# First norm modulated in four groups with a chunk-by-chunk first FFN pair, and the last attention stage's splits one stage earlier

### Which function is being tuned?

```python
mod_l = (silu(c) @ ada_w[i] + ada_b[i])        # 9 x 1024 columns; mod_c the same from c_ctx
def modulate(x, g, shift, scale): return rms_norm(x, g) * (1 + scale) + shift
def ffn_half_step(xs, md, k, g, w_in, w_out):
    h = modulate(xs, g, md[3 * k], md[3 * k + 1])
    gate, up = jnp.split(h @ w_in, 2, axis=-1)
    return xs + 0.5 * md[3 * k + 2] * ((silu(gate) * up) @ w_out)
# layer 1's mixer, per head: p = softmax(q k^T), a = p0 - lam * p1, o = rms_norm(a v, sub_g), then o @ w_o
```

### What was edited?

The two-column products of all 16 shift and scale chunks now run on TensorE, in four groups of two chunks each; VectorE's share of them and the sums behind it are gone. The load order is group 0, the first weight pair, group 1, and after the token transposes groups 2 and 3 (8.4 MB in all). The two gate chunks come later, by a load behind the first norm and products behind the second FFN pair. The squares of the tokens are summed on TensorE as they come, not on Pool. The first norm goes by group, latent and context together, and the first pair takes each chunk for gate and up with products of groups 2 and 3 in between. In attention, the split of the first `w_o` pair and of the first two normed heads moves from the last stage into the one ahead; in the last stage output chunks 0 and 1 stand around the first scores, chunk 2 and the spread of head 6 ahead of the values.

```diff
-FIRST_DVE = ((1, 0), (3, 0), (5, 0), (4, 2))
-FIRST_PE = ((0, ADA_CH), (2, ADA_CH), (4, 2))
-ADA_OWN = 2
+GROUPS = DC // 2
+GATE_FIRST = 2 * DC
+GATE_CH = ADA_CH * ADA_FIRST - GATE_FIRST
...
-            first = ada_w[0].rearrange("(k p) (u n) -> p k u n", p=P, n=ADA_COLS)
-            for u in range(ADA_FIRST):
-                sp.dma_start(first_raw[u], first[:, :, u, :]).then_inc(first_in[u], 16)
+            first = ada_w[0].rearrange("(k p) (m n) -> p k m n", p=P, m=N_MOD)
+
+            def load_first(g):
+
+                for m in range(2):
+                    sp.dma_start(first_raw[:, g, :, m, :], first[:, :, m, 2 * g * P:2 * (g + 1) * P]).then_inc(first_in[g], 16)
...
-                        for f in range(2):
+                        for f in range(int(n == 0), 2):
                             in_pair(0, f, False)
                         sp.wait_ge(h_ready[1], DC * (2 * n + 1))
+                        if n == 0:
+                            sp.dma_start(gate_raw[:], first[:, :, 2, 0:GATE_CH * P]).then_inc(gate_in, 16)
                         load_granule(n, 0)
...
+            load_first(0)
+            for ch in range(2):
+                load_unit(ch, 0, wslot(w_raw, ch, DC),
+                          w_in[0, 0].rearrange("(k p) (u n) -> p k u n", p=P, n=P)[:, :, ch * FC, :])
+            load_first(1)
+            sp.wait_ge(xt_done, DC)
+            load_first(2)
+            load_first(3)
             load_ffn(0)
...
-            sum_chunks(0)
+            for s_ in range(2):
+                inv_rms_tokens(0, s_)
...
-                    if not do_a and s < 2:
-                        split_hi(s, PAIR_WO, DC)
-                    if not do_a:
-                        out_hi(s)
+                    if not do_a and s < QT:
+                        out_hi(s + 2)
                 if do_a:
                     if not (isinstance(h, int) and h == HEADS - 1):
                         act.wait_ge(qkv_done, TT * (h + 1))
                         head_w_hi(h + 1)
+                    else:
+                        act.wait_ge(qkv_done, TT * HEADS)
+                        for ch in range(2):
+                            split_hi(ch, PAIR_WO, DC)
+                        for j in range(2):
+                            out_hi(j)
                     if isinstance(h, int) and h == 0:
                         for t in range(QT, TT):
                             square_act(0, t)
+                if not do_a:
+                    out_hi(HEADS - 2)
                 if do_b:
...
+            for j in range(DC):
+                act.wait_ge(x_ready, j + 1)
+                if j >= 2:
+                    act.wait_ge(x_sums, j - 1)
+                act.activation(sq[:, j % 2, :], xT[:, j, :], ACT.Square).then_inc(sq_ready, 1)
             for ch in range(2):
                 split_hi(ch, 0, DC)
-            norm_act(0)
+            for j in range(DC):
+                for s_ in range(2):
+                    norm_hi(0, s_, j)
             ffn_act(0, DC)
...
-                        first = 1
+                        if k:
+                            first_unit((0, 2, 3, 5)[k], b, True)
+                            first = 1
+                        else:
+                            first_pair()
+                            for ch in range(2):
+                                unit(ch, 1, DC, lambda j: h_hi[:, j], lambda j: h_lo[:, j], n)
+                            gate_products()
+                            first = 2
                     for lo, hi, ada in spans(k, q * PART_PAIRS, first, FP, SUM_LAG):
                         with pe.Fori(lo, hi) as f:
                             for ch in range(2):
@@ -1342,7 +1371,7 @@
                             reduce_granule(k, q * PART_PAIRS + FP + m - SUM_LAG)
                     first = k == 0 and q == 0
                     if first:
-                        out_pair(0, beside(k, FP, SUM_LAG), 3)
+                        out_pair(0, beside(k, FP, SUM_LAG), 1)
...
+            def first_products(g, cols=(0, 1)):
+
+                pe.wait_ge(first_in[g], 32)
+                for c_ in cols:
+                    for m in range(2):
+                        at = first_at(g, m) + 2 * c_
+                        for j in range(DC):
+                            last = pe.matmul(pv[:, 2 + g % 2, at:at + 2], first_raw[:, g, j, m, c_ * P:(c_ + 1) * P],
+                                             cs[:, j::DC], start=(j == 0), stop=(j == DC - 1))
+                last.then_inc(first_done, 1)
...
+            def gate_products():
+
+                pe.wait_ge(gate_in, 16)
+                for c_ in range(GATE_CH):
+                    at = 2 * (GATE_FIRST + c_)
                     for j in range(DC):
-                        last = pe.matmul(pv[:, 2, c0:c0 + 2], first_raw[u][:, j, m * P:(m + 1) * P],
-                                         cs[:, j::DC], start=(j == 0), stop=(j == DC - 1))
-                last.then_inc(first_done, 1)
-
-            def first_sums(i):
-
-                u, m0 = FIRST_DVE[i]
-                pe.wait_ge(first_step, DC * (i + 1))
-                for m in range(m0, ADA_CH):
-                    c0 = 2 * (ADA_CH * u + m)
-                    for s_ in range(2):
-                        last = pe.matmul(pv[:, 2, c0 + s_:c0 + s_ + 1], first_acc[:, i, s_, m * P:(m + 1) * P],
-                                         ones[:, 0:1], start=True, stop=True)
-                last.then_inc(first_done, 1)
+                        pe.matmul(pv[:, 2, at:at + 2], gate_raw[:, j, c_ * P:(c_ + 1) * P], cs[:, j::DC],
+                                  start=(j == 0), stop=(j == DC - 1))
+
+            def token_sums(j):
+
+                pe.wait_ge(sq_ready, j + 1)
+                own = j == DC - 1
+                for s_ in range(2):
+                    for t in range(*tiles(0, s_)):
+                        at = TT * own + t
+                        last = pe.matmul(sum_cols(s_)[:, at:at + 1], sq[:, j % 2, t * P:(t + 1) * P], ones[:, 0:1],
+                                         start=(j == 0 and t == tiles(0, s_)[0] or own), stop=(j >= DC - 2), skip_group_check=True)
+                    if own:
+                        last.then_inc(var_done, 1)
+                if not own:
+                    last.then_inc(x_sums, 1)
+
+            def first_pair():
+
+                for ch in range(2):
+                    pe.wait_ge(split_ready[ch], 2)
+                for g in range(GROUPS):
+                    for j in (2 * g, 2 * g + 1):
+                        for s_ in range(2):
+                            pe.wait_ge(h_ready[s_], j + 1)
+                        for ch in range(2):
+                            last = chunk(ch, j, DC, h_hi[:, j], h_lo[:, j], NT)
+                            if j == DC - 1:
+                                last.then_inc(unit_done[ch], 1)
+                    if g + 2 < GROUPS:
+                        first_products(g + 2)
...
+                    if not do_a and s == 0:
+                        out_chunk(0)
                     if do_b and s < QT:
                         score(g, s)
+                    if not do_a and s == 0:
+                        out_chunk(1)
                     if do_b and 1 <= s <= QT:
                         turn_weights(g, s - 1)
-                    if not do_a:
-                        for j in WO_BESIDE[s]:
-                            out_chunk(j)
                 if do_a:
                     project(h, TT - 1, DC // 2, DC)
+                else:
+                    out_chunk(2)
+                    out_spread(h - 2)
                 if do_b:
                     values(g)
-                if do_c:
+                if do_c and do_a:
                     out_spread(h - 2)
                 if do_a:
...
+                if j >= 2:
+                    token_sums(j - 2)
             pe.wait_ge(in_par, N_PAR * 16)
             for t in range(2):
                 last = pe.transpose(pv[:, 3, t * P:(t + 1) * P], pstage[:, t, :], ident[:])
             last.then_inc(par_t, 1)
-            first_sums(0)
-            first_products(1)
-            for s_ in range(2):
-                sums_most(0, s_)
-                sums_last(0, s_)
-            first_sums(1)
-            first_products(2)
+            pe.wait_ge(cs_ready, 1)
+            first_products(0, (0,))
+            token_sums(DC - 2)
+            token_sums(DC - 1)
+            first_products(0, (1,))
             for s_ in range(2):
                 spread(0, s_)
-            first_sums(2)
-            first_sums(3)
+            first_products(1)
...
+            out_chunk(3)
+            out_sums(HEADS - 1)
             out_chunk(4)
-            out_sums(HEADS - 1)
-            out_chunk(5)
-            out_chunk(6)
             out_spread(HEADS - 1)
-            out_chunk(7)
+            for j in range(5, HEADS):
+                out_chunk(j)
...
-                        add_bias(0, ADA_CH * ADA_FIRST, ADA_CH * (ADA_FIRST + FP - 2))
```

(170 more changed lines are left out.)

### What did one profiled run look like?

How to read it: one execution, slowest core, us unless ns; L and a number is a source line. 1 busy time by engine, 2 the same in 40 slices (tenths; PEclk the granted TensorE clock), 3 DMA queues, 4 the chain that set the end, 5 groups by cost and what they waited for, 6 DMA issues and landing times.

```text
span 2604.5 us, 40617 instructions
## 1 busy us (share of the span) xinstructions
PE 2510.9 (96%) x14679; PEld 2223.4 (85%) x14679; DVE 1598.4 (61%) x2500; ACT 874.5 (34%) x1358; POOL 436.7 (17%) x524
## 2 busy tenths in 40 slices
PE   6999999999799999999999999999899988999999
PEld 6888888888788888888889999998889977788887
DVE  6788667224678867883484756574777774433332
ACT  1333223122533322332242433243456553322221
POOL 2022111001212211110100000001477751000000
PEclk6899999999899999999999999999899999899999
DMA  6355543221145544542111222122110101233332
GB/s 222 109 149 157 145 126 105 64 75 39 33 133 150 168 129 129 149 145 67 44 57 57 81 59 79 50 80 65 49 49 24 48 25 57 73 100 94 93 102 87
DMA packets 363902, 238.77 MB, mean 92 GB/s; under 512 B 7633, under 2 KB 362546, under 8 KB 363826
## 3 DMA queue, kind: packets, MB, share of 16 engines
q1 hardware_dynamic: 361984, 237.01, 31.2%
q10 hardware_dynamic: 1842, 0.77, 0.1%
HBM read 235.65 MB, written 2.10 MB: 91 GB/s over the span
## 4 chain that ended last, share of the span: by engine, by line
PE 89%; DVE 5%; issue 2%; ACT 2%; POOL 1%; DMA 0%; SPq 0%; ACTq 0%; DVEq 0%; POOLq 0%
PE pu L1225 62%; PE pu L1373 11%; PE pv L1511 5%; PE pu L1233 3%; PE pu L1548 1%; DVE h_lo L2070 1%; PE pv L1539 1%; PE pu L1529 1%; DVE xn L2062 1%; POOL sqa L632 1%; PE pv L1301 1%; PE pu L1484 1%; DVE mx L2169 1%; PE pu L1635 1%; DVE a L2188 0%
## 5 line engine op out<-in xcount | busy, mean ns | idle before, releaser
L1225 PE MATMUL pu<-h_hi,w_hi 128*128 128x512 f32 x1776 | 506.9, 350 | 1.9 <-DVE w_lo L1757 1.8
L1225 PE MATMUL pu<-h_lo,w_hi 128*128 128x512 f32 x1776 | 506.2, 349 | 0.0
L1225 PE MATMUL pu<-h_hi,w_lo 128*128 128x512 f32 x1776 | 504.9, 348 | 0.0
L1757 DVE TENSOR_TENSOR w_lo<-w_raw,w_hi 128x1024 fp32r<-128x1024 f32 (+3 forms) x228 | 310.5, 1362 | 242.6 <-ACT w_hi L755 234.6
L755 ACT ACTIVATE w_hi<-w_raw 128x1024 fp32r<-128x1024 f32 (+3 forms) x228 | 247.8, 1088 | 574.1 <-PE pu L1225 510.0
L1774 DVE SCALAR_TENSOR_TENSOR ada_acc<-ada_raw,cs,ada_acc 128x384 f32<-128x384 f32 x588 | 337.3, 615 | 10.7 <-DVE ada_acc L1774 1.8
L1225 PEld LDWEIGHTS pu<-h_hi,w_hi 128*128 128x128 f32 x1776 | 284.1, 188 | 48.6 <-DVE w_lo L1757 2.2
L1225 PEld LDWEIGHTS pu<-h_hi,w_lo 128*128 128x128 f32 x1776 | 285.3, 188 | 46.3
L1225 PEld LDWEIGHTS pu<-h_lo,w_hi 128*128 128x128 f32 x1776 | 284.0, 188 | 44.1
L1985 DVE SCALAR_TENSOR_TENSOR xT<-pu,gate,xT 128x512 f32 (+3 forms) x136 | 81.3, 633 | 332.2 <-PE pu L1225 329.1
L684 POOL TENSOR_TENSOR ada_acc<-ada_acc,ada_parts 128x768 f32<-128x768 f32 x84 | 142.3, 1694 | 707.3 <-ACT ada_parts L762 667.0
(11 more groups left out here) (266 smaller groups left out, 4540.2 us busy)
## 6 DMA issues: line engine op xcount, KB each, us to landing
w_raw<-in_ffn_w_in SPq DMA_DIRECT2D x138, 512.0 KB, 3.9
ada_raw<-in_ada_w SPq DMA_DIRECT2D x84, 768.0 KB, 4.7
w_raw<-in_ffn_w_out SPq DMA_DIRECT2D x48, 704.0 KB, 4.6
w_raw<-in_ffn_w_in SPq DMA_DIRECT2D x76, 256.0 KB, 3.0
w_raw<-in_diff_w_qkv SPq DMA_DIRECT2D x24, 512.0 KB, 5.4
first_h<-in_ada_w SPq DMA_DIRECT2D x4, 1536.0 KB, 20.1
w_raw<-in_ffn_w_out SPq DMA_DIRECT2D x16, 384.0 KB, 3.5
w_raw<-in_ffn_w_out SPq DMA_DIRECT2D x16, 320.0 KB, 3.1
```

The source lines that it names most:

```text
L1225: last = pe.matmul(banks(ch, s_), w[:, j, :], r[:, SEG[s_]], start=(j == 0 and i == 0), stop=(j == k - 1 and i == 2))
L1757: dve.tensor_tensor(w_lo[:, ch, 0:k * P], w_raw[:, ch, 0:k * P], w_hi[:, ch, 0:k * P].bitcast(F32), ALU.subtract).then_inc(split_ready[ch], 1)
```

### How fast was the old version?

| what | us |
|---|---|
| median of 3 timed runs | 2604.01 (2602.99 to 2610.74) |
| profiled execution, and its span | 2606.32, 2604.5 |
| TensorE busy / VectorE busy in the span | 2510.9 / 1598.4 |
| granted TensorE clock 40 to 80 us, 90 to 120 us | 0.50, 1.00 |
| one norm step on VectorE, 512 and 256 columns (scale; low part the same) | 0.75, 0.48 |
| successive 512-column matmuls begin, first pair, before and after the clock rises at 82 us | 0.43, 0.23 apart |
| VectorE busy of 2140 to 2160 us (last attention stage), TensorE | 18.98, 14.24 |
| power of the latent tokens' variance on Pool; spread of both on TensorE | 1.02; 2.91 |

### What was predicted before the run?

The prediction took TensorE's waits for data and VectorE to bound the start, and VectorE the last attention stage. About 20 us net from the start and 6 us from attention were to give 2578 us, range 2568 to 2591.

### What happened to the run time?

The kernel now needs 0.74% more time.

The kernel became slower: 2627.89 us (median of four, 2617.91 to 2629.23) against 2604.86 us before (median of four too), ratio 1.0074 with a 95% interval of 1.006 to 1.0087, which is 16 to 23 us. The profiled execution took 2617.91 us and is the fastest of the four, so its trace shows 11.6 us of the loss (span 2616.1 against 2604.5).

What follows compares the result with a forecast made beforehand.

Steps and rivals of the forecast that it cites:

- the size of a product: In the start, shift and scale products: 0.22 us each, 7 us for group 0's 32, later product groups 5 to 7 us.
- The two gate chunks: Gate products, moved out of the start, count against the gain with 2.3 us.
- the sums: In the start, group 0's products, the sums and the spread (2.9 us) end near 33 us, group 1's products near 40.
- the pair was to end near 72 us: First FFN pair: four groups at 4 to 8 us, two product groups between; end near 72 instead of 97.65 us.
- VectorE was freed: In the start, VectorE without its shares splits the weights (2.35 us) and norms group 0 (about 5 us) by then.
- The load of group 0: In the start, tokens and group 0, 5.2 MB at about 300 GB/s, are in at about 22 us.
- The exposed split: Gate and up of the first pair end together, so the next weight split is exposed: about 2.6 us lost.
- The way to slower that the prediction named: Start: shorter pieces and gate load halve the transfer rate, groups land some 25 us later: 2613 us; slower 0.03.
- The attention stage: Last attention stage, VectorE the limit: splits and low parts leave its chain, 4 us; with waits 6 us gained.

Runs made afterwards that it cites:

- the change's start alone: The start of the change with the attention stage of the kernel before, against the kernel before: 2629.29 us, ratio 1.0078.

### Why was the prediction wrong?

**The main cause.** The change made TensorE's own small matmuls the path of the start. The two-column products of shift and scale cost TensorE 45.9 us and the one-column sums of the squared tokens 20.6 us, and nothing of that is hidden: TensorE has no gap from 20 us to the end of the first FFN pair at 112 us. With only half of each product summed (22.0 us of products) the second pair began 24.6 us earlier, and the kernel took 2599.44 us instead of 2627.89. With the sums put back on Pool alone it took 2615.30, and with both 2591.82, 13.9 us below before.

Up to the second pair, TensorE had 38.7 us of such products and sums before the change (33.0 us of products and of sums of VectorE's shares, 5.7 us of sums of squares) and 15.8 us of waits (9.15, 3.57 and 3.12 us). It now has 66.5 us and no such wait. That is 27.8 us of added work for 15.8 us of waits; with 2.2 us more for the pair's own matmuls and 1.4 us of wait behind the pair it comes to 15.6 of the 16.1 us by which the second pair is late.

**The step that failed: the size of a product.** The prediction priced a product at 0.22 us and a group of 32 at 7 us. That is the 10.38 us which the trace before shows for such products, divided by the 48 records of that row; but those are 24 products, since a float32 product leaves two records. At the lower clock a product costs 0.43 us, and group 1 took 13.65 us. All groups were put at some 26 us and took 45.9, 20 us more. The two gate chunks, 16 products, were put at 2.3 us and took 3.63; 0.14 us a product is again a row of before divided by its records (6.9 us for 48). The program text gives the count, three chunks by eight steps, and comparing it with the row would have shown the factor.

**The second step: the sums.** The prediction let the sums of squares and the spread end 4 us behind the first products, which beside the spread's 2.9 us leaves some 1 us for the sums, as if six one-column matmuls per chunk of tokens cost next to nothing between the transposes. Each chunk cost 2.56 us, so that the transposes with their sums ended at 36 us, where the transposes before had ended at 20. Together the two terms are about 40 us: the pair was to end near 72 us and ended at 112.

**What was right but not on the path.** VectorE was freed, as predicted, and normed a group in about 5 us; then it waited 9 to 10.5 us for TensorE's next products. The load of group 0 was put at 22 us; with the sums back on Pool, where TensorE waited for it, the products began at 24.60. The exposed split between first and second pair was put at 2.6 us and cost 1.43. The first FFN matmul did come earlier, at 71.49 for 77.26. But work that had been spread over TensorE, VectorE and Pool had moved to one engine, part of it between the chunks of the pair.

**The way to slower that the prediction named** was slow loads. It was not this: the DMA engines were at 0.17 of their time from 50 to 72 us, and TensorE, which the loads should have held up, had no gap.

**The clock.** TensorE ran most of the one- and two-column matmuls at its lower level (1.2 GHz), by their spacing: from 58 to 71 us records of products stand 0.213 us apart, while the gate products, behind a stretch of 512-column matmuls at 2.4 GHz, stand 0.11 apart (3.63 us for 32). The sums show both levels in the profile of the change's start alone: the first two sets of 12 records took 1.40 us each, the next four 2.56. In the profile of a repeat of the change a part of group 1's products ran at the shorter spacing (10.54 us instead of 13.65), and the second pair began 3.3 us earlier. At the price of the gate products the 256 records would be some 29 us instead of 45.9, so by this estimate a good third of the products' cost is the clock. That 29 is near the 26 of the prediction is chance: its 0.22 us was read from a stretch at the lower clock. The Trainium skill, "TensorE: Matmul & The Clock Gate", section "LDWEIGHTS (loading the stationary operand)", says that loading weights takes a time that goes by their columns, columns divided by 1.2 in ns; worked out from it, as an estimate, 128 columns take 107 ns. The spacing of the gate products agrees with it, 0.11 us a record for two columns multiplied (the record of one of their loads is longer, 0.19 us, as the records of successive loads overlap). The spacing of the lower clock, 0.213 us, is twice that, and there the measurement decides.

**The attention stage** was right in mechanism and mis-sized: 6 us forecast, 4.1 us in the profile and 3.4 us with that part alone (2602.80 against 2606.24). Without the splits between the steps VectorE waits 0.6 to 0.8 us in each of the later steps for the exponentials, so a part of what was taken away comes back as a wait.

**What stays open.** The spans of the two profiled executions of the change are 11.6 and 11.8 us above that of before; the timed medians are 20 and 23 us above. Both profiled executions were the fastest of their four (2617.9 and 2618.1; the others 2625 to 2629). Up to the third pair the change is 19.7 us late in the first profile and 16.4 in the second, so with the 4 us that the attention stage gives back the spans should be 15.6 and 12.4 us longer: the second nearly is, the first is 4 us short. The start alone was profiled in its slowest execution (2631.03): there the second pair is 13.4 us late, and the rest of its 24.7 us appears behind it, in part where the instructions are those of before. Some 3 us of that rest is the clock behind the gate products: there they took 4.24 us for 3.63, and the eight pairs of a 512- and a 256-column matmul that follow stand 0.64 to 0.8 us apart, where the change has 0.35 to 0.43. What makes the other stretches longer or shorter from one execution to the next was not found.

### What carries over to other kernels?

Price a small matmul from a row by the count in the program, not by the count of records, and at the clock of the stretch it will run in. A float32 matmul with one or two moving columns cost TensorE here 0.23 to 0.43 us, so moving vector work to it as a matrix by vector product is dear where it has other work to start. Before moving work to an engine in order to remove its waits, add the work up and set it against the waits: here it was 27.8 us of work for 15.8 us of waits.

### What did the runs show of the hardware that was not expected?

The granted clock and the spacing of matmuls did not agree in the first profile of the change. It records 1.00 for 20 to 72 us, yet its products stand 0.213 us apart; in the profile of the start alone the same products stand at the same spacing, and the record says 0.50. So the text above takes the clock from the spacing where the two differ. The 512-column matmuls that follow (0.64 us for a 512 and a 256 column pair) went to 0.35 us at 74.8 us.
